# First projection blocks in plain fp32, small transfers, taps and copies reordered, in a two-layer hybrid encoder

### What is the reference?

```python
h = jnp.concatenate([meta, x], axis=1)
for i in range(DEPTH):                      # 2 layers
    hn = rms_norm(h, norm_mix[i])
    h = h + (conv_gla_mixer(hn, ...) if i % 2 == 0 else gqa_axial_mixer(hn, ...))
    h = h + hierarchical_moe(rms_norm(h, norm_ffn[i]), ...)
return rms_norm(h, norm_final)

def conv_gla_mixer(h, w_in, conv_w, wg_f, bg_f, wg_b, bg_b, gla_norm_w, w_out):
    u = h @ w_in                            # blocks of 512 columns: a_b, a_c, a_x, (q, k), v, r; 32 gate columns
    y_a = a_b * centred_depthwise_conv3(a_c * a_x, conv_w)
    log_a_f = log_sigmoid(g_f @ wg_f + bg_f) / 16      # and log_a_b
    o = gla(q, k, v, log_a_f) + flipped gla(q, k, v, log_a_b)
    o = o * rsqrt(mean(o * o) + eps) * gla_norm_w
    y_b = o * silu(r)
    return concat([y_a, y_b]) @ w_out
```

### Which lines change?

The gates' weights and the q/k block (units 0 and 1) are multiplied in fp32 straight from where they land, with the fp32 normed features; they have no high or low parts any more. ScalarE issues three transfers at the start and not eleven; the other eight go to SyncE's queue, four behind the first block and four among the later parameters. The conv taps run in two pairs of blocks, the first of them earlier; the low part of `yb` moves from GpSimd to VectorE; GpSimd makes the low parts of units 12 and 14 in four pieces of 512 columns each. One ScalarE rounding and one VectorE low part of the output projection's weights move in their order. After the routing norm, ScalarE copies tile 1 of the residual first, then the three normed tiles, then the other two residual tiles, and the first gather waits for the first four of these only. A GpSimd memset is split in an early and a late part.

```diff
-        MIX_POOL = [mix_unit(0, 0, 0) + u for u in range(0, 2 * NSPLIT[0], 2)]
+        RAW = 2
+        MIX_POOL = range(RAW, 2 * NSPLIT[0], 2)
-        def low_mix(eng, ops, l, u):
+        def low_mix(eng, ops, l, u, pieces=1):
...
+            for k in range(pieces):
+                cols = slice(k * UNIT // pieces, (k + 1) * UNIT // pieces)
+                last = ops.tensor_tensor(mix_lo[slot][:, cols], slots[slot][:, cols], mix_buf(u)[:, cols].bitcast(f32), ALU.subtract)
+            last.then_inc(sem(mix_low_done(l, u)[0]), 1)
...
+            def gate_params():
+                sp.wait_ge(sem("pool_step"), 1)
+                sp.dma_start(wgate[0:RANK, 0:256], A["gla_w_gate_fwd"][0]).then_inc(sem("gla_params_in"), 16)
...
             def later_params():
+                    sp.dma_start(gla_gain[:, :], A["gla_norm_w"].rearrange("a d -> d a")).then_inc(sem("route_in"), 16)
+                    for t in range(3):
+                        sp.dma_start(conv_w[:, t, :], ...).then_inc(sem("route_in"), 16)
...
+                if b == 0:
+                    gate_params()
...
-            nc.gpsimd.tensor_copy(w_g_hi[:, :, :], w_g_in).then_inc(sem("pool_step"), 1)
-            nc.gpsimd.tensor_tensor(w_g_lo[:, :, :], w_g_in, w_g_hi[:, :, :].bitcast(f32), ALU.subtract)...
-            for u in range(0, 14, 2):
-                low_mix(pool, nc.gpsimd, 0, u)
-            for t in (1, 2, 0):
-                nc.gpsimd.tensor_tensor(yb_lo[:, :, cols], rsT[:, :, cols], yb_hi[:, :, cols].bitcast(f32), ALU.subtract)...
-            low_mix(pool, nc.gpsimd, 0, 14)
+            pool.memset(hn[:, 0, 0:6 * P + P], 0.0).then_inc(sem("pool_step"), 1)
+            for u in MIX_POOL:
+                low_mix(pool, nc.gpsimd, 0, u, 4 if u >= 12 else 1)
             pool.wait_ge(sem("hnT_ps"), KC + 1 + 3)
             pool.wait_ge(sem("logitsT_ps"), 1)
-            pool.memset(hn[:, 0, :], 0.0).then_inc(sem("pool_step"), 1)
+            pool.memset(hn[:, 0, 7 * P:D], 0.0).then_inc(sem("pool_step"), 1)
...
-                act.wait_ge(sem("pool_step"), 1)
-                act.dma_start(wgate[0:RANK, 0:256], A["gla_w_gate_fwd"][0]).then_inc(sem("gla_params_in"), 16)
...
             norm(0)
-            round_mix(0, 0, 0)
-            first_high(range(0, 4))
-            round_mix(0, 0, 1, (0,))
-            first_high(range(4, 8))
-            round_mix(0, 0, 1, (1,))
-            round_mix(0, 1, 0)
+            first_high(range(0, KC))
             nc.scalar.activation(gT[0:2 * RANK, :], B[2][0:2 * RANK, 0:T], ACT.Copy).then_inc(sem("q_ev"), 1)
+            round_mix(0, 1, 0)
+            round_mix(0, 1, 1)
             q_out(1)
-            round_mix(0, 1, 1)
...
+            round_mix(0, 7, 0)
             act.wait_ge(sem("y_raw"), 3 + 4)
             nc.scalar.activation(hnT_hi[:, 0:4, :], conv[:, :, :], ACT.Copy).then_inc(sem("y_hi"), 1)
-            round_mix(0, 7, 0)
...
-                    for t in tiles:
...
-                    for t in tiles:
-                        tokens_out(t)
+                    tokens_out(1)
+                    normed_out(1)
+                    normed_out(2)
+                    normed_out(0)
+                    tokens_out(0)
+                    tokens_out(2)
...
-                scaled(0)
-                for c in range(1, KC):
-                    scaled(c)
-                    low(c - 1)
-                low(KC - 1)
+                for c in range(KC):
+                    scaled(c)
+                for c in range(KC):
+                    low(c)
...
-            low_mix(dve, nc.vector, 0, 1)
+            def taps(blocks):
+                for tap in range(3):
+                    for m in blocks:
...
             conv_input(1)
             head_norm(1, 2)
+            taps((0, 1))
             head_norm(2, 0)
             low_mix(dve, nc.vector, 0, 11)
             conv_input(2)
             conv_input(3)
-            for tap in range(3):
-                for m in range(4):
...
+            taps((2, 3))
+            gated_out(0, 1)
+            gated_out(1, 2)
+            gated_out(2, 0)
+            for i, t in enumerate((1, 2, 0)):
+                nc.vector.tensor_tensor(yb_lo[:, :, cols], rsT[:, :, cols], yb_hi[:, :, cols].bitcast(f32), ALU.subtract)...
...
-            low_mix(dve, nc.vector, 0, 15)
-            for m in range(4):
-                mixed(m)
+            mixed(0)
+            mixed(1)
+            low_mix(dve, nc.vector, 0, 15)
+            mixed(2)
+            mixed(3)
...
-                last = split_product(B[2][0:2 * RANK, 0:T], (w_g_hi[:, c, :], w_g_lo[:, c, :]), features(c, 0, T), ...)
+                last = mm(B[2][0:2 * RANK, 0:T], w_g[:, c, :], hn32[:, c, :], start=(c == 0), stop=(c == KC - 1))
+            def raw_chunks(m, bank, chunks):
+                for c in chunks:
+                    pe.wait_ge(sem(f"mix_w{c // 4}"), 16)
+                    last = mm(bank[:, 0:T], slots[c // 4][:, c % 4 * W + m * P:c % 4 * W + m * P + P], hn32[:, c, :], start=(c == 0), stop=(c == KC - 1))
+                if chunks[-1] == KC - 1:
+                    last.then_inc(sem("proj_ps"), 1)
-            feature_major(w, 0, B[3])
+            raw_chunks(0, B[3], range(0, KC))
             gate_tile(0)
             for t in (1, 2):
-                    last = split_product(B[4][:, 0:T], w(c, P, 2 * P), features(c, 0, T), c == 0, c == KC - 1)
+                raw_chunks(1, B[4], range(4 * t - 4, 4 * t))
                 gate_tile(t)
-            feature_pair(w, (2, 3), (B[5], B[6]))
+            raw_chunks(2, B[5], range(0, KC))
+            raw_chunks(3, B[6], range(0, KC))
             w = mix_weights(0, 1)
+            pe.wait_ge(sem("hnT_dve"), KC)
...
                 def expert_loads():
+                    if l == 0:
+                        pe.wait_ge(sem("hn_ready"), HN_BEFORE[2])
-                    pe.wait_ge(sem("hn_ready"), HN_BEFORE[2 + 2 * l])
+                    pe.wait_ge(sem("hn_ready"), HN_BEFORE[1] + 4 if l == 0 else HN_BEFORE[4])
```

More of the change, by code:

```diff
@@ L121, in build_program @@
         ROW = [2, 1, 0]
-        hT = rows[:, 3 * D:3 * D + KC * T].rearrange("p (c n) -> p c n", c=KC)
+        hT = rows[:, 6 * D - KC * T:6 * D].rearrange("p (c n) -> p c n", c=KC)
         with ExitStack() as plain:
@@ L129, in build_program @@
         scratch = sb("scratch", [P, SCRATCH])
-        w_g_lo = sb("w_g_lo", [P, KC, 2 * RANK], f32r)
-        w_g_hi = sb("w_g_hi", [P, KC, 2 * RANK], f32r)
+        w_g = sb("w_g", [P, 2, KC, 2 * RANK])[:, 0, :, :]
         assert SCRATCH + 4 * KC * RANK == (HOME - MIX_RING) * UNIT
-        w_g_in = ring[:, MIX_RING * UNIT + SCRATCH:MIX_RING * UNIT + SCRATCH + 2 * KC * RANK].rearrange("p (c r) -> p c r", c=KC)
         hnT_hi = sb("hnT_hi", [P, KC, T], f32r)
@@ L226, in build_program @@
         v = h[:, 0:3, 0:W]
-        hn32 = scratch[:, spent[0] - 48 - 2048 - 2048 - 3 * W - 8 * T:][:, 0:KC * T].rearrange("p (c n) -> p c n", c=KC)
+        hn32 = scratch[:, spent[0] - 48 - 2048 - 2048:][:, 0:KC * T].rearrange("p (c n) -> p c n", c=KC)
         squared = [la[:, :, :].rearrange("p a b -> p (a b)")[:, 0:D]] + [state[:, 4 * i:4 * i + 4, :, :].rearrange("p a b c -> p (a b c)") for i in range(2)]
@@ L327, in mix_low_done @@
             mine = n in MIX_POOL
-            return ("mix_lo_pool" if mine else "mix_lo_dve"), sum((i in MIX_POOL) == mine for i in range(n + 1))
-        def low_mix(eng, ops, l, u):
+            return ("mix_lo_pool" if mine else "mix_lo_dve"), sum((i in MIX_POOL) == mine for i in range(RAW, n + 1))
+        def low_mix(eng, ops, l, u, pieces=1):
             n = mix_unit(l, 0, 0) + u
             slot = u % MIX_RING
-            eng.wait_ge(sem("mix_hi"), n + 1)
-            ops.tensor_tensor(mix_lo[slot][:, :], slots[slot], mix_buf(u)[:, :].bitcast(f32), ALU.subtract)\
-               .then_inc(sem(mix_low_done(l, u)[0]), 1)
+            eng.wait_ge(sem("mix_hi"), n + 1 - RAW)
+            for k in range(pieces):
+                cols = slice(k * UNIT // pieces, (k + 1) * UNIT // pieces)
+                last = ops.tensor_tensor(mix_lo[slot][:, cols], slots[slot][:, cols], mix_buf(u)[:, cols].bitcast(f32), ALU.subtract)
+            last.then_inc(sem(mix_low_done(l, u)[0]), 1)
         def wait_mix_read(eng, l, b):
@@ L460, in first_units1 @@
                     unit(1, i)
+            def gate_params():
+                sp.wait_ge(sem("pool_step"), 1)
+                sp.dma_start(wgate[0:RANK, 0:256], A["gla_w_gate_fwd"][0]).then_inc(sem("gla_params_in"), 16)
+                sp.dma_start(wgate[RANK:2 * RANK, 256:512], A["gla_w_gate_bwd"][0]).then_inc(sem("gla_params_in"), 16)
+                sp.dma_start(wgate[2 * RANK:2 * RANK + 1, 0:256], A["gla_b_gate_fwd"]).then_inc(sem("gla_params_in"), 16)
+                sp.dma_start(wgate[2 * RANK:2 * RANK + 1, 256:512], A["gla_b_gate_bwd"]).then_inc(sem("gla_params_in"), 16)
             def later_params():
+                with nc.allow_non_contiguous_dma("1664 single elements, once"):
```

(99 more changed lines are left out.)

### What did one profiled run look like?

The page is one execution under the profiler, slowest core; times in us unless marked ns, Lnnn a source line. Parts: engine busy times, 40 slices in busy tenths (PEclk is TensorE's granted clock), DMA queues, the critical chain, the costliest instruction groups (busy, mean ns, idle before and its releaser), DMA issues.

```text
span 725.4 us, 11354 instructions
## 1 busy us (share of the span) xinstructions
PE 629.6 (87%) x4820; PEld 407.6 (56%) x4820; DVE 273.4 (38%) x606; ACT 186.6 (26%) x374; POOL 65.0 (9%) x38
## 2 busy tenths in 40 slices
PE   3799999996899999789799999999789996777764
PEld 2488999986567457247234345668547473234331
DVE  2544536853113322321324498932323221211214
ACT  3466153414101010001003356832311110001003
POOL 1512133400000000000000550000000000000000
PEclk9999999997999999989999999999899998899889
DMA  9973333599599999999999534049999999999994
GB/s 301 283 240 117 117 117 105 194 422 376 195 424 422 400 421 419 421 421 422 418 397 386 218 148 152 23 153 417 400 396 421 421 419 421 421 422 420 421 403 172
DMA packets 58814, 233.33 MB, mean 322 GB/s; under 512 B 14402, under 2 KB 14708, under 8 KB 37252
## 3 DMA queue, kind: packets, MB, share of 16 engines
q1 hardware_dynamic: 54736, 232.28, 80.8%
q10 hardware_dynamic: 4020, 0.24, 0.4%
HBM read 231.44 MB, written 1.05 MB: 320 GB/s over the span
## 4 chain that ended last, share of the span: by engine, by line
PE 60%; DMA 13%; SPq 10%; DVE 9%; ACT 4%; issue 2%; ACTq 1%; POOL 0%; DVEq 0%
PE bank L1959 11%; DMA ring<-in_moe_w_up 7%; PE bank L2024 6%; PE bank L2048 6%; PE bank L1997 5%; SPq L414 5%; PE bank L1634 5%; PE bank L1636 4%; PE bank L1635 4%; PE bank L2011 4%; DMA ring<-in_moe_w_gate 4%; SPq L411 3%; PE bank L2121 2%; DMA tail<-in_moe_w_down 2%; SPq L417 1%
## 5 line engine op out<-in xcount | busy, mean ns | idle before, releaser
L1959 PE MATMUL bank<-ring,hnT 128*32 128x256 f32 (+1 forms) x1480 | 128.4, 429 | 31.3 <-DMA ring<-in_moe_w_up 13.4
L1959 PEld LDWEIGHTS bank<-ring,hnT 128*32 128x32 f32 x1480 | 64.8, 119 | 75.2 <-issue 34.2
L2048 PE MATMUL bank<-moe_scratch 128*128 128x512 f32 (+1 forms) x160 | 79.0, 617 | 3.7 <-DVE moe_scratch L1402 2.0
L1370 DVE TENSOR_TENSOR h<-bank,h 128x512 f32<-128x512 f32 (+1 forms) x80 | 55.1, 689 | 49.7 <-PE bank L2048 49.5
L1634 PE MATMUL bank<-hnT_hi,mix_hi 128*128 128x272 f32 x224 | 66.8, 298 | 2.4 <-DVE hnT_lo L1225 1.3
L1636 PE MATMUL bank<-hnT_lo,mix_hi 128*128 128x272 f32 x224 | 64.8, 289 | 0.0
L1635 PE MATMUL bank<-hnT_hi,mix_lo 128*128 128x272 f32 x224 | 64.4, 288 | 0.0
L1997 PE MATMUL bank<-ring,moe_scratch 128*32 128x512 f32 x404 | 58.6, 596 | 1.6 <-DMA spare<-in_moe_w_down 0.6
L2024 PE MATMUL bank<-sel,hn 128*128 128x256 f32 x240 | 59.0, 405 | 0.0
L2024 PEld LDWEIGHTS bank<-sel,hn 128*128 128x128 f32 x240 | 57.9, 336 | 0.0
L1387 DVE TENSOR_TENSOR moe_scratch<-moe_scratch,bank 128x256 f32<-128x256 f32 x16 | 6.7, 422 | 134.2 <-ACT moe_scratch L859 134.2
(11 more groups left out here) (330 smaller groups left out, 916.6 us busy)
## 6 DMA issues: line engine op xcount, KB each, us to landing
ring<-in_moe_w_gate SPq DMA_DIRECT2D x45, 1024.0 KB, 26.1
ring<-in_moe_w_down SPq DMA_DIRECT2D x44, 1024.0 KB, 19.1
ring<-in_moe_w_up SPq DMA_DIRECT2D x41, 1024.0 KB, 23.9
ring<-in_sc_w_in SPq DMA_DIRECT2D x12, 1024.0 KB, 11.8
tail<-in_moe_w_up SPq DMA_DIRECT2D x7, 1024.0 KB, 24.4
ring<-in_moe_w_gate SPq DMA_DIRECT2D x13, 512.0 KB, 6.4
ring<-in_moe_w_up SPq DMA_DIRECT2D x13, 512.0 KB, 7.2
ring<-in_moe_w_down SPq DMA_DIRECT2D x13, 512.0 KB, 18.4
```

The lines of the kernel that those rows point to most:

```text
L1370: nc.vector.tensor_tensor(hh, B[[7, 4][k % 2]][0:n, :], hh, ALU.add).then_inc(sem(f"h_added{l}"), 1)
L1959: return mm(bank[at, :], xT[:, c, mine], right, start=(c == 0), stop=(c == KC - 1))
L2048: mm(B[[7, 4][k % 2]][0:m, :], selgT[:, TILE_AT[t]:TILE_AT[t] + m], y[:, half, :], start=True, stop=True).then_inc(sem(f"sc_ps{l}"), 1)
```

### How fast was the old version?

| | |
|---|---|
| time, median of 3 | 727.29 us (726.95 to 729.27) |
| profiled execution, its time | 727.5 us |
| its span | 725.4 us |
| PE busy | 629.6 us (87%) |
| DVE busy | 273.4 us (38%) |
| ACT busy | 186.6 us (26%) |
| POOL busy | 65.0 us (9%) |
| DMA | 233.33 MB, mean 322 GB/s |

### What did the forecast say?

TensorE's order of work was taken to set the pace up to the first expert layer. Gains of 6.0, 1.3 and 2.88 us, together 10.2, off 727.3 gave 717 us, range 712 to 723.

### Did it help?

New time over old: 0.9853, so faster.

| | before | after |
|---|---|---|
| time, median | 728.28 us (726.95 to 729.64, 4 runs) | 717.47 us (716.12 to 719.2, 4 runs) |
| ratio, 95% interval | 1 | 0.9853 (0.9821 to 0.9884) |
| span of the profiled execution | 725.4 us | 717.4 us |
| PE busy | 629.6 us (87%) | 631.5 us (88%) |
| DVE, ACT, POOL busy | 273.4, 186.6, 65.0 us | 268.3, 183.5, 58.0 us |

The kernel is 10.8 us faster, and TensorE is busy a little longer than before: what went was waiting. The profiled execution of the changed kernel took 719.2 us, the longest of its four, so the two spans lie only 8.0 us apart.

What follows compares the result with a forecast made beforehand.

Steps and rivals of the forecast that it cites:

- The start: Up to half of the first v block: earlier norm and fp32 projections move that point from 48.29 to 42.3 us, gain 6.0.
- The stall behind the taps: Path ending in the low part at 139.16 us: taps and low parts moved on VectorE free TensorE of 1.3 us stall.
- The copies after the routing norm: Before the first gather: it no longer waits behind the residual copies, 2.88 us from 173.23.
- Their stream moves earlier by as much, and the rest of the kernel follows: From the expert layers on: weights fetched into slots TensorE frees come 10.2 us earlier, taking 727.3 to 717 us.
- The way to end slower: At the front: all 80 fp32 records at 0.60 us take 48 us, v block 22 late, end near 744; slower 0.04.

### Why was the prediction right, and two of its steps were not?

The kernel went from 728.28 to 717.47 us, and 717 was predicted. The main cause: TensorE, whose order of work sets the pace up to the first expert layer, reaches the first gather of tokens at 162.21 us where it stood at 176.14, 13.9 us earlier, because it no longer waits for the norm, the low parts and ScalarE's copies. About 3 us of this lead were lost again, since 10.8 us are left in the medians, and a stop of that size stands at one place of the first expert layer, which the prediction did not know of. The prediction had a lead of 10.2 us and no loss. So its mechanism was right up to the first gather, but that the time came out within 0.5 us is luck: a lead 3.7 us too small and a loss of 3.1 us that it left out nearly cancelled.

- *The start, 6.0 us predicted, 6.6 measured.* The step was that small transfers on ScalarE hold up the norm, and that fp32 products cost TensorE time but need no high and low parts. The second half of the first v block starts at 41.7 us, where it stood at 48.29. The prediction priced an fp32 record of 272 columns at 0.256 us; it takes 0.241, which is 0.9 us over the 64 records of q and k. Its 5.8 us for the 16 records of the gates lay between two rates, with no row that gives them, and 5.97 were measured. Undone one at a time: the kernel before with the transfers alone moved gains 4.1 us there and ends at 724.11 us (727.83 for the kernel before beside it), and the changed kernel with the transfers put back still gains 2.2 and ends at 724.87. The fp32 products pay although q and k take 15.4 us in place of 12.1: with the transfers alone moved, TensorE waits 6.3 us for low parts in front of that point, in the changed kernel 0.7 us for the first features. 4.9 of the 6.3 us are the wait for VectorE's first low part of the features, which takes 3.62 us, against 0.42 for the next, while GpSimd computes a low part of the weights.
- *The stall behind the taps, 1.3 us predicted.* It is gone: TensorE's waits list no low part between the start and the routing. No run undid this part alone. With small waits elsewhere, 1.9 us went between the v block and the end of the output projection (161.48 to 153.02, 8.5 us in all).
- *The copies after the routing norm, 2.9 us predicted, 5.4 measured.* This is the first wrong step, a term sized too small. The 2.9 us of residual copies were right (with the old order put back they take 2.95 us in front of the gather again). Left out were the GpSimd memset that ScalarE had waited for, 1.1 us, and 1.7 us by which products and transposes in front of the copies ran faster: the 24 transposes took 4.06 us at a granted clock of 0.69 before and 2.82 us at 1.00 after, the six products ahead of them 1.27 and 0.84. (0.2 us go off the sum, since the selection now ends last.) The 1.7 can't be put down to the change: with ScalarE's old order put back, and with the transfers put back, the transposes took 4.33 us again, though neither edit touches them (the clock is told of below). With the old order put back alone, the gather came 4.8 us later and the kernel took 724.01 us.
- *"Their stream moves earlier by as much, and the rest of the kernel follows".* This step was that the expert weights, fetched into slots that TensorE frees, carry the lead to the end. The first half held: the gate weights of the last group of experts in layer 0 land at 348.25 us, 13.6 earlier. The second half is the other wrong step. TensorE stops four records into the product with these weights for 3.05 us, awaiting nothing, and runs on at a granted clock of about a half, so the product takes 10.3 us and not 5.2 in the profiled execution. A low clock after the wait for the weights is not enough to explain it: with that wait filled by products of constants the product ran at a granted clock of 1.00 in 3.59 us, and the kernel still took 718.21 us, because TensorE stood still for 4.37 us in front of the filling. The cause is where the code stands: this product comes behind a loop that is skipped, and the change took 80 instructions out in front of it (4820 matmuls and as many weight loads before, 4780 after). Eight products added inside the skipped loop, which execute nothing and only move the code behind it by 32 instructions, remove the stop and give 714.03 us (ratio 0.9817, 0.9792 to 0.9842); 44 such products in the kernel before bring the same stop and 730.78 us (1.0045, 1.0027 to 1.0063). With the stop removed the time is 13.05 us below the kernel before of the same comparison, 727.08: then the rest does follow, nearly by the 13.5 us that its gather (162.60) came earlier. By the times as they stand the stop costs the changed kernel 3.4 us, by the gains over the kernels before measured beside them 2.2.
- *The way to end slower* was that all early fp32 records run at the slow pace of 0.60 us. That did not happen: the 16 gate records took 5.97 us, 0.37 each, and the q and k records ran at 0.241 us from the first on. (By its own terms that case puts the v block 20 us late and the end near 743 us, not 22 and 744.)

What stays open is when the granted clock falls. In all eight kernels profiled it is at the lower of its two levels once behind the output projection. In five, the kernel before among them (163.7 to 167.0 us), this stretch lies on the transposes in front of the copies, and the kernel before had a second one on its first gather (174 to 180.5). In the changed kernel (163.3 to 166.6) and the two that differ from it only around the last group's gate product, it lies on the first gather instead, which took 5.98 us where it took 6.01 before. Why it falls here or there no run shows. Nor is it known why the clock in the last group's gate product falls further after the stop in some profiles than in others (the product took 5.1 to 6.1 us after it).

### What carries over to other kernels?

Sum a change along the engine that paces the stage, and at each wait that goes ask what would have ended next: here the memset in front of the copies cost 1.1 us beside their 2.9, and the selection on VectorE ends last once both are gone. Moving work off an engine's start pays only as far as the next wait allows, so price both parts alone and together. When a change edits a program with a skipped loop, look behind the skip for a gap that awaits nothing: moving the code by 32 instructions, with products in the loop that never run, was worth 2.2 to 3.4 us here.

### What did the runs show of the hardware?

TensorE can stand still behind a skipped loop with nothing awaited. It did so for 4.37 us when work was at hand at once. It stood still again, for 2.4 to 3.4 us a few records later, in the kernels whose code lay as in the changed one, while weights kept the DMA engines at 99%; moving the code brought this second stop and took it away. One instruction queue moves packets of 16 KB (0.69 MB in 42 packets in the changed kernel). All four profiles with the second stop have 42 of them; the kernel before, the one with the transfers alone moved and the one with the eight products added have 41, and the filled kernel, which stops in layer 1 too, has 42. So a wait for instructions is the reading that fits. It is not shown by itself, since a packet also lands during the product in kernels without the stop.

The Trainium skill's page "Advanced Engine Details and Errata", section "ISA Cache", gives lines of 16 KB or 256 instructions each, and the Trainium skill's page "Runtime: NRT & Kernel Launch", section "Terms", an instruction memory refilled in 16 KiB blocks; the size of the packets agrees. What a refill behind a skip costs, neither section says; the runs here show the gaps above.

VectorE's subtraction of 128x272 took 3.62 us while GpSimd ran one of 128x2048, and 0.42 us right after it.
